# A split-weight decoder block on 8 cores: the weight remainders move to VectorE, the level masks move to the PSUM evacuation, and a reciprocal becomes an exp

**Profile.** One profiled execution on the slowest core, in us unless ns is written; L12 is line 12 of the kernel. 1 busy time (PEld: TensorE's weight loads), 2 busy tenths in 40 slices (PEclk: granted clock), 3 DMA queues, 4 the chain that ended last, 5 costly groups with the idle time before them and its releaser, 6 DMA issues.

```text
span 1301.4 us, 13605 instructions; the slowest of 8 cores (1278.8 to 1301.4 us)
## 1 busy us (share of the span) xinstructions
PE 1050.1 (81%) x4774; PEld 803.3 (62%) x4774; DVE 994.1 (76%) x987; ACT 696.6 (54%) x834; POOL 517.4 (40%) x263
## 2 busy tenths in 40 slices
PE   4999789989999878978886788687777778777776
PEld 2686577877777756757664675465455555445554
DVE  3554787776678788788879768888888888888885
ACT  4734533544444456544444556676666766666663
POOL 3011224234334334143331534554544545555552
PEclk9999989989999989989887889999999998899898
DMA  8222656373646365445417588999999999999980
GB/s 277 65 82 80 210 148 202 86 206 111 181 157 191 98 160 179 129 127 180 104 71 260 166 286 279 302 306 292 303 307 307 310 305 298 318 329 329 323 280 17
DMA packets 93268, 272.00 MB, mean 209 GB/s; under 512 B 11248, under 2 KB 29808, under 8 KB 92688
## 3 DMA queue, kind: packets, MB, share of 16 engines
q1 hardware_dynamic: 91856, 266.87, 65.0%
q0 software_dynamic: 1344, 4.26, 0.8%
HBM read 266.31 MB, written 4.78 MB: 208 GB/s over the span
## 4 chain that ended last, share of the span: by engine, by line
PE 37%; DVE 37%; ACT 12%; issue 6%; DMA 5%; POOL 1%; SPq 1%; ACTq 0%; DVEq 0%
DVE w_lo L1201 21%; PE ps L729 12%; PE ps L741 11%; ACT w_hi L948 9%; PE ps L750 6%; DMA w_raw<-w_stream_in 4%; DVE y_t L1210 3%; PE ps L912 2%; POOL w_lo L632 1%; DVE mix L1556 1%; PE ps L744 1%; DVE xpad_t L1387 1%; PE ps L838 1%; PE ps L899 1%; DVE decay L1439 1%
## 5 line engine op out<-in xcount | busy, mean ns | idle before, releaser
L1201 DVE TENSOR_TENSOR w_lo<-w_raw,w_hi 128x1024 fp32r<-128x1024 f32 x176 | 288.1, 1654 | 108.7 <-ACT w_hi L948 107.4
L632 POOL TENSOR_TENSOR w_lo<-w_more,w_hi 128x1024 fp32r<-128x1024 f32 x91 | 239.4, 2631 | 277.5 <-ACT w_hi L948 277.5
L948 ACT ACTIVATE w_hi<-w_raw 128x1024 fp32r<-128x1024 f32 x245 | 252.8, 1052 | 152.0 <-PE ps L741 60.8
L632 POOL TENSOR_TENSOR w_lo<-w_raw,w_hi 128x1024 fp32r<-128x1024 f32 x69 | 174.7, 2532 | 322.9 <-ACT w_hi L948 322.9
L1201 DVE TENSOR_TENSOR w_lo<-w_more,w_hi 128x1024 fp32r<-128x1024 f32 x144 | 263.3, 1867 | 48.2 <-ACT w_hi L948 48.1
L948 ACT ACTIVATE w_hi<-w_more 128x1024 fp32r<-128x1024 f32 x235 | 238.0, 1050 | 85.7 <-PE ps L741 80.6
L729 PE MATMUL ps<-act_hi,w_hi 128*128 128x512 f32 x384 | 176.4, 459 | 5.5 <-DVE w_lo L1201 3.4
L741 PE MATMUL ps<-w_hi,own_s 128*128 128x512 f32 x288 | 130.4, 453 | 43.4 <-DVE w_lo L1201 33.7
L741 PE MATMUL ps<-w_hi,u_s 128*128 128x512 f32 x256 | 120.6, 471 | 49.4 <-DVE w_lo L1201 35.2
L729 PE MATMUL ps<-act_lo,w_hi 128*128 128x512 f32 x384 | 158.3, 412 | 0.0
L729 PE MATMUL ps<-act_hi,w_lo 128*128 128x512 f32 x384 | 157.5, 410 | 0.0
(11 more groups left out here) (271 smaller groups left out, 1581.5 us busy)
## 6 DMA issues: line engine op xcount, KB each, us to landing
w_raw<-w_stream_in SPq DMA_DIRECT2D x245, 512.0 KB, 6.2
w_more<-w_stream_in SPq DMA_DIRECT2D x235, 512.0 KB, 5.9
x_raw<-x_t_in SPq DMA_DIRECT2D x4, 1024.0 KB, 13.1
kv_scratch<-s_t POOLq DMA_DIRECT2D x16, 256.0 KB, 2.9
g_bc<-gb_scratch SPq DMA_DIRECT2D x8, 256.0 KB, 7.9
b_bc<-gb_scratch SPq DMA_DIRECT2D x8, 256.0 KB, 10.5
ks<-kv_scratch SPq DMA_DIRECT2D x8, 256.0 KB, 4.7
vs<-kv_scratch SPq DMA_DIRECT2D x8, 256.0 KB, 5.4
```

What stands on the lines that cost most here:

```text
L632: tt(w_lo[:, n % SPLIT, :], raw(n), w_hi[:, n % SPLIT, :].bitcast(F32), ALU.subtract)\
L948: run(w_hi[:, n % SPLIT, :], raw(n), ACT.Copy).then_inc(w_hi_ready, 1)
L1201: tt(w_lo[:, n % SPLIT, :], raw(n), w_hi[:, n % SPLIT, :].bitcast(F32), ALU.subtract)\
```

**Timings so far.**

- Time, 3 runs: 1297.73 us median, 1296.81 to 1300.06
- Profiled execution: span of the slowest core 1301.4 us; of the eight cores 1278.8 to 1301.4
- Busy in the span: PE 1050.1 us (81%), DVE 994.1 (76%), ACT 696.6 (54%), POOL 517.4 (40%)
- DMA: 272.00 MB, mean 209 GB/s

**Task.**

```python
h = rms_norm(x, attn_norm)
qkv, z, a, b, xb, yb, gate_gdn, gate_lru = split(h @ w_in)         # 10256 columns
o_gdn = gated_deltanet_branch(qkv, z, a, b, ...)                   # chunked delta rule, 8 heads of 128
o_lru = rglru_branch(xb, yb, ...)                                  # recurrence over positions, 1024 wide
merged = sigmoid(gate_gdn) * (o_gdn @ w_branch_gdn) + sigmoid(gate_lru) * (o_lru @ w_branch_lru)
x = x + merged @ w_out
x = x + square(relu(rms_norm(x, mlp_norm) @ w_up)) @ w_down        # 2048 -> 8192 -> 2048
out = rms_norm(x, final_norm)
```

**Patch.** All 480 remainders are made on DVE, none on POOL. The inverse multiplies the unmasked L by X: since half of each block pair's columns are all that is new at a level, PE takes only those columns of X (`half_of`, 64 of 128), and the mask is applied where the product is taken out of PSUM, now by DVE (128 by 4x64 elements) in place of ACT's copy (128 by 4x128). The subtraction after it covers half the columns too. `ltm_last` becomes a copy of one 64x64 corner by ACT. In the recurrence ACT computes a itself as an exp of `thr` (`decayed`), and the form with the reciprocal goes away on DVE. The masks that POOL builds once at the start change with it, and constants 0.5 become 0.25.

```diff
-LEVELS = [1 << n for n in range(7)]
+LEVELS = [1 << n for n in range(1, 6)]
...
-def by_pool(n):
-
-    return n % 3 == 2
...
+        def half_of(tile3d, n, odd=0):
+
+            return tile3d.rearrange("p h (b two r) -> p h b two r", two=2, r=LEVELS[n])[:, :, :, odd, :]
+
+        def compact(tile3d, n):
+
+            return tile3d.rearrange("p h (b r) -> p h b r", r=LEVELS[n])
...
-            def split(n):
-                pool.wait_ge(w_hi_ready, n + 1)
-                tt(w_lo[:, n % SPLIT, :], raw(n), w_hi[:, n % SPLIT, :].bitcast(F32), ALU.subtract)\
-                    .then_inc(w_split[n % RAW], 1)
...
-            def level_mask(u, n):
-
...
-                elif n >= 2 or u:
-
-                    pool.wait_ge(p_done, 5 * u + max(n - 1, 0))
-                dst = ltm_last[:, :, :] if n == len(LEVELS) - 2 else ltm[:, n % 2, :, :]
-                tt(dst, lt[:, :, :], all_heads(level[:, n + 1, :]), ALU.mult).then_inc(ltm_ready, 1)
...
-            for n in range(LOOK):
-                if by_pool(n):
-                    split(n)
             for n, part, jobs in walk():
-                if n is not None and part == 0 and n + LOOK < len(PIECES) and by_pool(n + LOOK):
-                    split(n + LOOK)
...
             def heads(out4, lhs, rhs):
                 for h in range(GH):
-                    mm = nc.tensor.matmul(out4[:, h, :], lhs[:, h, :], rhs[:, h, :], start=True, stop=True)
+                    mm = nc.tensor.matmul(out4[:, h, :], lhs[:, h, :], rhs[:, h], start=True, stop=True)
                 return mm
...
                 elif s >= 3 and s % 2 == 1:
                     n = (s - 3) // 2
-                    pe.wait_ge(ltm_ready, 6 * u + n + 1)
                     if n:
...
                         pe.wait_ge(xs_ready, u + 1)
-                    heads(bank4(B_P), ltm[:, n % 2], xs).then_inc(p_done, 1)
+                    heads(bank4(B_P, P // 2), lt, half_of(xs[:, :, :], n)).then_inc(p_done, 1)
                 elif s >= 4:
                     n = s // 2 - 2
                     pe.wait_ge(p_copied, 5 * u + n + 1)
                     if n < 4:
-                        heads(bank4(B_X), xts, prod).then_inc(xx_done, 1)
+                        heads(bank4(B_X, P // 2), xts, prod_e).then_inc(xx_done, 1)
                     else:
...
                         pe.wait_ge(kt_used, u + 1)
-                        heads(bank4(B_XT), prod, xts).then_inc(xx_done, 1)
+                        heads(bank4(B_XT, P // 2), prod, half_of(xts[:, :, :], n, 1)).then_inc(xx_done, 1)
...
                 elif s == 1:
-                    pe.wait_ge(ltm_ready, 6 * u + 6)
+                    pe.wait_ge(last_ready, u + 1)
                     pe.wait_ge(xr_copied, u + 1)
                     heads(bank4(B_R), ltm_last, vnew).then_inc(lxr_done, 1)
...
                     run(tla[:, :], thr[:, :], ACT.Tanh, scale=nsp2[:, i:i + 1], bias=nsp2[:, i:i + 1]).then_inc(tla_ready, 1)
+                    run(decayed, thr[:, :], ACT.Exp, scale=nsp4[:, i:i + 1], bias=nsp4[:, i:i + 1]).then_inc(decayed_ready, 1)
                     act.wait_ge(gx_done, i + 1)
                     run(thi[:, :], ps[:, B_N, :], ACT.Tanh, scale=0.5, bias=half_bx[:, i:i + 1]).then_inc(gx_read, 1)
...
                 if s == 6:
-                    act.wait_ge(tla_ready, i + 1)
+                    act.wait_ge(decayed_ready, i + 1)
                     run(thr[:, :], tla[:, :], ACT.Sqrt, scale=-1.0).then_inc(rt_ready, 1)
...
-                elif s >= 3 and s % 2 == 1:
-                    act.wait_ge(p_done, 5 * u + (s - 1) // 2)
-                    run(prod[:, :, :], bank4(B_P), ACT.Copy).then_inc(p_copied, 1)
+                elif s == 3:
+
+                    act.wait_ge(lt_ready, u + 1)
+                    if u == 0:
+                        act.wait_ge(last_cleared, 1)
+                    else:
+                        act.wait_ge(lxr_done, u)
+                    run(ltm_last[0:P // 2, :, P // 2:], lt[0:P // 2, :, P // 2:], ACT.Copy).then_inc(last_ready, 1)
...
                     elif job == "gated" and stage == 0:
                         act.wait_ge(lru_ready, HEADS)
-                        run(lru_s[:, :, 0, :], yg[:, :, :], ACT.Copy, scale=0.5).then_inc(gated_hi, 1)
...
             def split(n):
-                if by_pool(n):
-                    return
                 dve.wait_ge(w_hi_ready, n + 1)
                 tt(w_lo[:, n % SPLIT, :], raw(n), w_hi[:, n % SPLIT, :].bitcast(F32), ALU.subtract)\
                     .then_inc(w_split[n % RAW], 1)
...
-                if s == 6:
-
-                    dve.wait_ge(tla_ready, i + 1)
-                    chain.then(ts(gel, tla[:, :], -1.0, 1.0, ALU.mult, ALU.add))
-                if s in (6, 7):
-
-                    half = gel[:, (s - 6) * T // 2:(s - 5) * T // 2]
-                    chain.then(nc.vector.reciprocal(half, half))
                 if s == 8:
                     dve.wait_ge(gx_read, i + 1)
                     stt(out=thi[:, :], in0=thi[:, :], scalar=1.0, in1=xc[:, :], op0=ALU.add, op1=ALU.mult).then_inc(xc_used, 1)
                     dve.wait_ge(xc_used, i + 1)
-                    chain.then(tt(thi[:, :], thi[:, :], gel, ALU.mult))
+                    dve.wait_ge(decayed_ready, i + 1)
+                    chain.then(stt(out=thi[:, :], in0=decayed, scalar=1.0, in1=thi[:, :], op0=ALU.add, op1=ALU.mult))
                 if s == 9:
                     dve.wait_ge(rt_ready, i + 1)
                     chain.then(tt(thi[:, :], thi[:, :], thr[:, :], ALU.mult))
-                    chain.then(stt(out=tla[:, :], in0=tla[:, :], scalar=1.0, in1=gel, op0=ALU.add, op1=ALU.mult))
-                    chain.then(nc.vector.tensor_tensor_scan(gel, tla[:, :], thi[:, :], 0.0, ALU.mult, ALU.add))
-
-                    tt(yg[:, i, :], yg[:, i, :], xpad[:, CONV - 1 + OWN0:], ALU.mult).then_inc(lru_ready, 1)
+                    chain.then(nc.vector.tensor_tensor_scan(tla[:, :], decayed, thi[:, :], 0.0, ALU.mult, ALU.add))
+
+                    tt(yg[:, i, :], yg[:, i, :], tla[:, OWN0:], ALU.mult).then_inc(lru_ready, 1)
...
+                        chain.then(nc.vector.memset(prod[:, :, :], 0.0))
+                        nc.vector.memset(ltm_last[:, :, :], 0.0).then_inc(last_cleared, 1)
                     else:
 
-                        dve.wait_ge(ltm_ready, 6 * u)
+                        dve.wait_ge(last_ready, u)
                         dve.wait_ge(p_done, 5 * u)
...
-                    chain.then(tt(xts[:, :, :], lt[:, :, :], all_heads(level[:, 0, :]), ALU.mult))
+                    chain.then(tt(xts[:, :, :], lt[:, :, :], all_heads(pairs[:, :]), ALU.mult))
                     chain.then(tt(xts[:, :, :], all_heads(ident[:, :]), xts[:, :, :], ALU.subtract))
                     nc.vector.transpose(flat(xs), flat(xts)).then_inc(xs_ready, 1)
+                elif s >= 3 and s % 2 == 1:
+                    n = (s - 3) // 2
+                    dve.wait_ge(p_done, 5 * u + n + 1)
+                    mask = level[:, n, :].unsqueeze(1).to_broadcast([P, GH, P // 2])
+                    if n < 4:
+                        tt(prod_e[:, :, :], bank4(B_P, P // 2), mask, ALU.mult).then_inc(p_copied, 1)
+                    else:
+
+                        tt(half_of(prod[:, :, :], n), compact(bank4(B_P, P // 2), n), compact(mask, n), ALU.mult)\
+                            .then_inc(p_copied, 1)
                 elif s >= 4 and s % 2 == 0:
                     n = s // 2 - 2
                     dve.wait_ge(xx_done, 5 * u + n + 1)
                     if n < 4:
-                        chain.then(tt(xs[:, :, :], xs[:, :, :], bank4(B_X), ALU.subtract))
+                        part = half_of(xs[:, :, :], n)
+                        chain.then(tt(part, part, compact(bank4(B_X, P // 2), n), ALU.subtract))
                         nc.vector.transpose(flat(xts), flat(xs)).then_inc(x_ready, 1)
                     else:
-                        tt(xts[:, :, :], xts[:, :, :], bank4(B_XT), ALU.subtract).then_inc(x_ready, 1)
+                        part = half_of(xts[:, :, :], n, 1)
+                        tt(part, part, compact(bank4(B_XT, P // 2), n), ALU.subtract).then_inc(x_ready, 1)
...
```

More of the change, by code:

```diff
@@ L378, in build_program @@
                     state = sb("state", [P, GH, P], where=units)
-                    ltm = sb("ltm", [P, 2, GH, P], where=units)
+                    prod_e = sb("prod_e", [P, GH, P // 2], where=units)
                     ltm_last = sb("ltm_last", [P, GH, P], where=units)
@@ L599, in _ @@
             chain = Count(pool, pool_chain)
-            tt = nc.gpsimd.tensor_tensor
             nc.gpsimd.memset(ones[:, :], 1.0).then_inc(const_ready, 1)
@@ L615, in _ @@
             chain.then(nc.gpsimd.memset(causal[:, :], 1.0))
-            chain.then(nc.gpsimd.memset(level[:, :, :], 0.0))
+            chain.then(nc.gpsimd.memset(pairs[:, :], 0.0))
+            later = pairs[:, :].rearrange("p (b h) -> p b h", h=2)[:, :, 1]
```

(11 more changed lines are left out.)

28 lines of the change are left out of this document (8 added, 20 removed).

**Forecast.** It took PE, with gaps, as the bound until 687 us, and late the DVE/POOL pair (1.61 us a piece) close to DMA (1.60). 1301.4 - 48 - 32 - 2 + 4 = 1223 us span, less 3.7: 1219; range 1200 to 1240.

**Effect.** The kernel now needs 6.5% less time.

The changed kernel takes 1217.5 us (median of three runs, 1212.6 to 1218.1); the kernel before took 1298.9 us (median of four). The ratio is 0.935, 95% interval 0.933 to 0.938. The forecast was 1219 us. A fourth run of the changed kernel took 1249 us with the four cores of one half of the chip at a lower clock; runs of that kind are left out of all times and ratios in this text. The time came out as forecast, but the two large terms did not: the early one was too small by at least 16 us and the late one too large by at least 7. What the two leave was hidden by where the profiled run lay among the others. So the rest of this text is about the terms.

The account below looks back on a forecast made before the run.

Parts of the forecast that it names:

- The late stretch, -48: From 806 us on: DMA alone bounds at 327 GB/s, -24 us, and a shorter end after the last load, -24 us.
- The tail: After the last load lands: 12 us to the end in place of 36.4, -24 us.
- DVE's load until piece 191, -28: Until 806 us: splits +78, evacuations +17, reciprocals -28, halved subtractions -8, stops behind POOL -87, in us of DVE work.
- The early path, -32: From 400 to 806 us: two thirds of PE's 48 us of waits for DVE or ACT go; bounds 0 and -48.
- Halved columns, -2: Inversion matmuls on PE: halving the columns of 80 groups saves 4 us of PE, of which 2 count.
- The moved evacuation, +4: Inversion: DVE instead of ACT takes P out of PSUM 40 times, costing 4 us; bounds 0 and 49 us.
- The signs: Changed profile: remainders at 1.22 us, POOL nearly empty, late DMA share 1.00, PE's early waits down two thirds; also failure signs.
- (A): Rival: the early stretch gives nothing, or the engines miss DMA's rate; 1240 to 1275 us, chance 0.19.
- (B): Rival: late memory rate rises to 358 GB/s, another 37 us off; 1180 us, or 1165; chance 0.08.
- (C): Rival: the moved evacuations starve PE; slower than before only if they eat 78 us, 2.0 each; chance 0.04.
- (D): Rival: PE idles 0.7 us a late piece and its clock falls, +33 us, about 1250 us; chance 0.04.
- (E): Rival: no change, as something other than POOL holds DVE up; 1294 to 1302 us, chance 0.03.

Follow-up runs that it names:

- e2: Changed kernel with every third weight remainder back on POOL, for all pieces: 1286 us, ratio 0.989.
- e4: Changed kernel with every third weight remainder back on POOL from piece 192 on only: 1264 us, ratio 0.972.
- e11: Changed kernel with loads from piece 192 on cut to their first 512 columns, engines still working on all 1024: 1129.6 us, ratio 0.869.
- e6: Changed kernel with the recurrence of before, its reciprocals on DVE: 1239.3 us, ratio 0.956.
- e9: Changed kernel with 80 more small DVE products of 128x128 ahead of the splits of pieces 100 to 159: 1228.7 us, ratio 0.947.
- e5: Changed kernel with POOL's level masks, the full 128 columns and ACT's copy of P back: 1224.6 us, ratio 0.944.

**Why the prediction came out as it did.**

*What bounds the kernel.* Right for the late stretch: DVE and POOL's lock held it (e2 and e4 bring back its 482 us to within 4), and DMA bounds it without the lock (e11). For the early one the prediction named PE, with gaps; e6 and e9 show that DVE's load is felt there at about 0.73 us for each.

*The late stretch, -48.* Measured -41 in the mean of the cores, -39 on core 4 (495 to 456.5 us from piece 191 to the span's end). The tail was right: 12.6 us for the forecast 12. The term that was too large is the DMA one: core 4 got 325, then 313 GB/s, not 327, and 143.6 MB were moved after piece 191 (315 GB/s by 456 us), where the same count before gave 142.9; both hold the output's 0.5. They took 444 us, 323 GB/s, where 435 were forecast: some 7 us of the 9 are the rate, 2 the bytes.

*DVE's load until piece 191, -28.* Measured -50 (586.2 to 535.9 us, core 4). Of the 22 us that were missed, 9 are what "I leave at nothing" covered: an operation that is gone (L1373, 3.3 us) and one product less (L1382, 5.5). The other 12 or so are stops behind POOL, which were put at 87 us: with 63 splits more (77), the evacuations (17), the reciprocals (-28), the halved subtractions (-8) and these 9, what is left of -50 is 99. The splits themselves, 63 more, cost only 48.8 us net of their stops; the conv taps lost 24 us, and the recurrence's scans 4 (L1387, 14.0 to 9.8).

*The early path, -32, with -2 and +4: -30.* Measured -46 in the mean, -52 on core 4. This is the step that failed most. I took two thirds of the 48 us of waits that the earlier trace rows show, by name. Those waits did go: w_lo, taps and transposes fell by 24 + 8 + 12 = 44 us, and with the 12 us more for P and the rest PE's idle time fell by 34 in the mean of the cores. But -48 was no bound, for two reasons. The list began at 400 us, and some 5 us of waits ahead of it went too. And the sum had no term for PE's busy time beyond the halved columns: it fell by 11.7 us in the mean (681.4 to 669.7). The halved columns account for 4 to 6 of these; the rest goes with the granted clock, which rose from 0.924 to 0.938 until piece 191 and fell again in e6 and e9. Where the 46 us come from, by part: 9 remainders, 26 exp, 11 masks.

*Halved columns, -2.* The three groups that were halved took 92.5 us of PE before (44.9 + 39.2 + 8.4) and 86.3 after, -6.2 on core 4. Against e5, which has the full columns and nearly the changed kernel's clock, it is -4.5 in the mean of the cores (90.4 to 85.9). A group of eight is still near 1.0 us, as the earlier trace rows said, and the forecast's 4 us was the right size. Whether it was right to count half of it no run shows: PE's whole busy time until piece 191 is the same in e5 and the changed kernel, 669.9 and 669.7 us.

*The moved evacuation, +4.* Too small, as far as the waits tell. The waits for P rose by 12 us, in the mean of the cores from 10.3 to 22.3, ten or so of up to 7.4 us and not forty of 1.2. The argument that PE has three pieces in hand held for most of the forty. It was outweighed by what the masks part gave back on transposes and taps, so that e5 is slower and not faster.

*The signs.* Most came: remainders at 1.22 us, POOL all but empty, `w_hi` waiting for DMA (97 us from 754 to 1180 us, 3 for PE), the end 12.6 us behind the last load, and PE's waits for L1440 and L1201 between 400 us and piece 191 (L1421 and L1176 now) down from 37.7 to 7.3 us on core 4. But the prediction also called itself wrong if the new evacuations appear as PE's longest waits, and from 400 us to piece 191 they do: 18.5 us in nine waits, the longest 7.4. The time came right in spite of that sign, because what the early stretch gave elsewhere was larger than the sum had it.

*The rivals.* (A) fell: the early stretch gave more than forecast. (By its own terms it begins at 1250 us, not 1240.) (B) fell in its size: 330 to 335 GB/s is the most any kernel here drew in that window; the Trainium skill's 358 (HBM Reference, Specifications (TRN2)) is not reached in any run. It was right in its doubt, though, for one load more raised the rate by 1 to 2%. (C) was real and small: 12 us of waits, not 78. (D) did not come: the granted clock is 0.96 from 754 to 1101 us, where PE is busy 286.9 of 347 us, so that it idles 0.28 us in a piece of 1.61 and not 0.7. (E) fell with the first row of the groups above.

Sum: late 7 to 9 us less than forecast, early 16 to 22 us more. On core 4 that left the profiled span at 1210.6 us instead of 1223, 13 us less. The runs' median then stands 7 us above that span, where the forecast took 4 us off, as before: 11 us the other way. A forecast within 2 us of the time was luck to that extent.

**What to carry to other kernels.**

A list of waits by name is not the bound of what a stretch can give: here it stood at 48 us, and on the slowest core 52 came. An experiment that adds small work to a busy engine shows what its load costs (here some 0.73 us for each, a good part of it through PE's clock), but the rate is good only for kernels of that shape: with POOL's splits it was 0.28. Parts of a change need not add up: undone one by one they cost 62 us, together they gave 46, because two of them were worth more with the third in place. So measure a part both alone and as the one left out. Before two-input VectorE work is shared out to GpSimd, compare the pair's time with VectorE's alone: here three pieces cost 4.8 us shared and 3.7 alone. And when a stretch turns DMA-bound, try one load more on its way, even at a DMA share of 1.00.

**What the hardware showed.**

Eight cores streaming at a share of 0.99 to 1.01 drew 319 to 334 GB/s with four loads of 512 KB on their way and 330 to 335 with five; core 4, the slowest of the changed kernel, went from 319 to 334. DVE work added between 450 and 700 us lowered TensorE's granted clock until piece 191 from 0.938 to 0.931 (e9) and 0.924 (e6), and the same matmuls took 8 and 11 us longer. A VectorE product of 128x128 takes 0.285 us. The reciprocal takes 1.75 us for 128x256, four times what a product of that size does (0.42). Remainders of 128x1024 in an unbroken row start 1.14 us apart, though each is recorded with 1.22; a sum of recorded lengths overstates a full queue by 7%. The lock reached the conv taps (0.745 us alone, 1.09 in the mean beside POOL) and the recurrence's scans too: eight of 128x512 took 14.0 us before and 9.8 after, 1.22 each.
